# Asking for x one group further ahead in the first stage, and spreading the q and k sums of squares of the second stage over the next block's products

### What is the reference?

```python
def rms_norm(x, w):
    xf = x.astype(jnp.float32)
    y = xf * lax.rsqrt(jnp.mean(xf * xf, axis=-1, keepdims=True) + NORM_EPS)
    return (y * w.astype(jnp.float32)).astype(x.dtype)

def l2norm(x):
    xf = x.astype(jnp.float32)
    return xf * lax.rsqrt(jnp.sum(xf * xf, axis=-1, keepdims=True) + NORM_EPS)
...
    proj = jnp.einsum('ntd,dc->ntc', xn, w_in)
    sb_q, sb_k, sb_v, sb_z, g_qkv, g_z, g_b, g_a = jnp.split(proj, splits, axis=-1)
...
    qkv, new_buf = causal_conv(g_qkv, gdn_buf, conv_w)
    qkv = jax.nn.silu(qkv)
    gq, gk, gv = jnp.split(qkv, [GDN_QK_WIDTH, 2 * GDN_QK_WIDTH], axis=-1)
    gq = l2norm(gq.reshape(n, t, GDN_HEADS, GDN_DK)) * (GDN_DK ** -0.5)
    gk = l2norm(gk.reshape(n, t, GDN_HEADS, GDN_DK))
```

### Which lines change?

In the first stage SP issues `load_x(2)` ahead of the loop, and in iteration j `load_x(j + 3)`, where it issued `load_x(j + 2)` before. The waits of the load and the two places of x are the same.

In the second stage the sums, the roots and the scalings of block n - 2 are handled part by part:

- TensorE gives the sum of part g directly behind item g + 1 of block n; where the block has no such item, behind its last one. So for a k block, sums 0, 1 and 2 stand behind items 1, 2 and 3, and sums 3 and 4 behind item 4.
- VectorE scales part g behind the copy of the same item.
- ScalarE gives the roots of block n - 2 ahead of `w.round` of block n + 3, not behind it, and loads by hand, once for each normalised block, a table set that holds both the logarithm and the exponential.
- In a convolved block `w.subtract` now stands behind the convolution and the scaling.

```diff
             for c in range(4, KC):
                 load_weights(c)
+            load_x(2)
             for j in range(NJ):
-                if j + 2 < NG:
-                    load_x(j + 2)
+                if j + 3 < NG:
+                    load_x(j + 3)
...
+    def sums_behind(n, m):
+
+        if n - 2 not in normed:
+            return []
+        count, last = len(blocks[n - 2][1]), len(blocks[n][1]) - 1
+        return [g for g in range(count) if min(g + 1, last) == m]
...
-                if n - 2 in normed:
-                    sums(n - 2)
+                    for m in sums_behind(n, k - first_item[n]):
+                        sum_of(n - 2, m)
...
             def roots(n):
 
+                nc.scalar.preload_act_table_set("natural_log_exp_and_others")
                 for m, g in enumerate(parts(n)):
...
             for n in range(NBLK):
+                if n - 2 in normed:
+                    roots(n - 2)
                 if n + AHEAD < NBLK:
                     w.round(act, n + AHEAD)
-                if n - 2 in normed:
-                    roots(n - 2)
...
                     for k in ks:
                         copy(n, k, y)
+                        scale_behind(n, k - ks[0])
...
                     copy(n, ks[-1], x[:, H:])
-                    if n + AHEAD < NBLK:
-                        w.subtract(dve, n + AHEAD)
                     dve.drain()
...
                              taps, GDN_TAPS).then_inc(convolved, 1)
                     dve.drain()
-                if n - 2 in normed:
-                    scale(n - 2)
+                    scale_behind(n, len(ks) - 1)
+                    if n + AHEAD < NBLK:
+                        w.subtract(dve, n + AHEAD)
```

More of the change, by code:

```diff
@@ L488, in _, with sum_of @@
             pe.wait_ge(const_set, 2)
[L490 to L498, removed]
+            def sum_of(n, m):
+                k, g = sums_before[n] + m, parts(n)[m]
+                pe.wait_ge(squared, k + 1)
+                if k >= 2:
+                    pe.wait_ge(logs, k - 1)
+                pe.matmul(ss[:, k % 2, 0:g.stop - g.start], ones[:], sq[:, k % 2, 0:g.stop - g.start],
+                          start=True, stop=True).then_inc(summed, 1)
             for n in range(NBLK):
@@ L574, in copy, with scale_behind @@
                                   ).then_inc(copied, 1)
[L576 to L579, removed]
+            def scale_behind(n, m):
+                for at in sums_behind(n, m):
+                    y, _, _ = buffer(n - 2)
+                    k, g = sums_before[n - 2] + at, parts(n - 2)[at]
                     dve.wait_ge(root_set, k + 1)
-                    dve.scalar_tensor_tensor(y[:, g], y[:, g], blocks[n][5], root[:, k % 2, 0:g.stop - g.start],
+                    dve.scalar_tensor_tensor(y[:, g], y[:, g], blocks[n - 2][5], root[:, k % 2, 0:g.stop - g.start],
                                              ALU.mult, ALU.mult).then_inc(scaled, 1)
```

### Where does the old version spend its time?

One profiled execution on the slowest core, in us unless ns is written; L12 is line 12 of the kernel. 1 busy time (PEld: TensorE's weight loads), 2 busy tenths in 40 slices (PEclk: granted clock), 3 DMA queues, 4 the chain that ended last, 5 costly groups with the idle time before them and its releaser, 6 DMA issues. The chain is left out here.

```text
span 1313.3 us, 19104 instructions; the slowest of 8 cores (1273.4 to 1313.3 us)
## 1 busy us (share of the span) xinstructions
PE 1078.3 (82%) x7165; PEld 933.7 (71%) x7165; DVE 604.0 (46%) x1363; ACT 571.1 (43%) x1158; POOL 160.8 (12%) x213
## 2 busy tenths in 40 slices
PE   4777889897997997729999938676876997689996
PEld 4777888796996996726555527554655786689996
DVE  4232325273472562536776743363422343356673
ACT  5444513525327237126767714332533443444443
POOL 4222200000000000011000031215554200000000
PEclk9889899899998998968999959786987997889998
DMA  5323211212221222257000057746557523334551
GB/s 128 109 80 83 80 59 69 69 65 73 69 80 57 69 80 82 93 143 186 1 9 1 1 134 195 204 130 183 149 166 246 185 60 109 108 130 161 177 161 34
DMA packets 125709, 138.49 MB, mean 105 GB/s; under 512 B 44134, under 2 KB 102178, under 8 KB 124082
## 3 DMA queue, kind: packets, MB, share of 16 engines
q1 hardware_dynamic: 114752, 103.03, 27.3%
q0 software_dynamic: 9216, 33.56, 7.5%
q10 hardware_dynamic: 1650, 0.69, 0.2%
HBM read 112.71 MB, written 24.53 MB: 105 GB/s over the span
## 5 line engine op out<-in xcount | busy, mean ns | idle before, releaser
L335 PE MATMUL proj_acc<-xh,proj_w_hi 128*128 128x412 f32 (+2 forms) x400 | 136.1, 340 | 0.0
L337 PE MATMUL proj_acc<-xh,proj_w_lo 128*128 128x412 f32 (+2 forms) x400 | 135.5, 339 | 0.0
L336 PE MATMUL proj_acc<-xl,proj_w_hi 128*128 128x412 f32 (+2 forms) x400 | 135.3, 338 | 0.0
L294 PE MATMUL rows_acc<-rows_hi,xh 128*128 128x260 f32 x272 | 87.2, 321 | 46.8 <-ACT rows_out L252 30.1
L294 PEld LDWEIGHTS rows_acc<-rows_hi,xh 128*128 128x128 f32 x272 | 58.9, 217 | 49.3 <-ACT rows_out L252 31.2
L295 PE MATMUL rows_acc<-rows_hi,xl 128*128 128x260 f32 x272 | 83.8, 308 | 0.0
L296 PE MATMUL rows_acc<-rows_lo,xh 128*128 128x260 f32 x272 | 83.7, 308 | 0.0
L309 DVE SCALAR_TENSOR_TENSOR xl<-rows_x,rows_w,xh 128x128 fp32r<-128x128 f32 (+1 forms) x128 | 42.7, 388 | 82.5 <-ACT xh L215 82.4
L778 PE MATMUL pattn_z<-pattn_sp,consts 128*128 128x264 f32 (+2 forms) x272 | 76.8, 399 | 3.3 <-DVE pattn_sp L900 3.2
L335 PE MATMUL proj_acc<-xh,pw_hi 128*128 128x412 f32 (+2 forms) x208 | 75.5, 363 | 3.4 <-DVE proj_eps L557 3.4
L335 PEld LDWEIGHTS proj_acc<-xh,proj_w_hi 128*128 128x128 f32 x400 | 76.0, 190 | 0.4
(11 more groups left out here) (345 smaller groups left out, 2705.4 us busy)
## 6 DMA issues: line engine op xcount, KB each, us to landing
buf<-in_w_finish SPq DMA_DIRECT2D x48, 512.0 KB, 3.9
tmp_gdn_kv<-proj_y_wide SPq DMA_DIRECT2D x8, 1028.0 KB
raw<-in_w_proj SPq DMA_DIRECT2D x16, 512.0 KB, 5.8
gdn_kv<-tmp_gdn_kv SPq DMA_DIRECT2D x16, 512.0 KB, 5.6
rows_x<-in_x SPq DMA_DIRECT2D x15, 512.0 KB
raw<-in_w_gdn SPq DMA_DIRECT2D x12, 512.0 KB, 3.7
out_vb<-rows_out SPq DMA_DIRECT2D x16, 260.0 KB, 2.3
out_k<-proj_y_wide SPq DMA_DIRECT2D x4, 1028.0 KB
```

Of the source, the lines that this page charges most:

```text
L294: pe.matmul(o, xh[:, c, toks], hi[:, c, cols], start=(c == 0), stop=False)
L335: pe.matmul(out, w_hi(c), x_hi(c), start=(n == 0), stop=False)
L336: pe.matmul(out, w_hi(c), x_lo(c), start=False, stop=False)
L337: mm = pe.matmul(out, w_lo(c), x_hi(c), start=False, stop=(n == KC - 1))
```

### How long did it take before?

| what | us |
|---|---|
| median of 3 runs | 1316.57 |
| lowest and highest run | 1307.2 and 1316.75 |
| the profiled execution | 1315.11 |
| span of its slowest core (core 0), the one read here | 1313.3 |
| spans of all 8 cores | 1273.4 to 1313.3 |
| core 0: first stage | 0 to about 174.9 |
| core 0: second stage | about 174.9 to 571 |
| core 0: the other three stages | about 571 to 1313 |

### What happened to the run time?

Run time went down by 6.8%.

The changed kernel took 1228.7 us in its profiled execution and 1247.7 in the median of four, against 1316.7 before; the ratio is 0.932, with a 95% interval of 0.922 to 0.942. In two of those four the cores of one die were granted a lower mean clock than the others (0.83 in one, 0.88 to 0.91 in the other, beside 0.92 to 0.94), and these took 1292.3 and 1266.7 us; the ratio leaves them out and is over executions of 1216.6 to 1228.7.

The account below looks back on a forecast made before the run. It took core 0's stages, serial between barriers, as bound by TensorE's waits for ScalarE's outputs and squares. 44.8 + 44.0 + 4.4 = 93.2 off 1315.1 gave 1221.9, say 1222 us; range 1206 to 1250.

Parts of the forecast that it names:

- The load of x: First stage: asking for x one iteration earlier brings 15 chunks from 137.5 to 92.7 us, 44.8 us less.
- what is late next is TensorE: 6.18 a chunk: First stage: with x no longer late, TensorE's own matmuls set the pace, 6.18 us for each of 15 chunks.
- 1.8 us to spare at the square: First stage: ScalarE's square that needs GpSimd's reduction has 6.18 - 4.37 = 1.8 us to spare.
- The sums: Second stage, k blocks: 6.72 us where 17.72 stood, 11.0 for each of four heads, 44.0 us less if TensorE nowhere waits.
- two bounds named for the ten records: Second stage, a k block's five sums: ten TensorE records cost at most 3.85 us; some 2 us more gained if they pipeline.
- The end of the list: Second stage's last short blocks: VectorE's wait of 1.93, subtraction of 1.23 and one 1.28 load go, 4.4 us less.
- comes later by a convolution's tail, but TensorE would have waited in any case: End of the list: another block's subtraction comes later, but TensorE would have waited anyway; no cost was added.
- x still sets the pace: First stage rival: each load waits like the longest, 7.6 us a chunk, only 21 us come back: 1243; chance 0.12.
- TensorE still waits for squares: Second stage rival: ScalarE comes late to squares or roots; half of the 44.0 staying gives 1244 us; chance 0.10.
- 0.4 + 1.2 of the estimate: Second stage, k block: sum 0 finds its square with some 0.4 us to spare, growing by about 1.2 as the subtraction moves.
- The clock is granted less: Both stages, rival: unresting TensorE gets a lower clock; gain gone at mean 0.83, 1334 us at 0.80; chance 0.05.
- rule of 13/16: Skill's rule: three cores running dense matmuls take a die to 13/16 clock; by it about 1326 us instead of 1222.

### Why was the prediction right, and where it missed?

**The load of x (44.8 predicted).** 137.5 - 92.7 = 44.8, and 45.6 over the whole first stage. That the two agree to a tenth is partly luck of the starting point: the 92.7 is TensorE's own pace and returned on every core (92.8 to 92.9), but the 137.5 belongs to the one execution that was read. From the 131.6 and 131.4 of the two runs that kept the old loads it would be some 39. The step "what is late next is TensorE: 6.18 a chunk" holds in the timeline and in the run with a third of the products, which also gives ScalarE's own loop, 4.26 where the prediction had worked out 4.37. Of the 1.8 us to spare at the square little shows as idle time in that place (0.5 us behind GpSimd), as ScalarE stands idle later, ahead of the factors.

**The sums (44.0 predicted, 11.0 a head).** The mechanism held at every k block, but the size was a little low. The timeline of TensorE before, from the q sum of the second head to that of the third:

```profile
385.47 0.62 PE L497 MATMUL proj_ss<-proj_sq,proj_ones 128*128 128x272 f32 x2
...
408.38 1.54 PE L497 MATMUL proj_ss<-proj_sq,proj_ones 128*128 128x412 f32 x4
...
426.43 0.29 PE L337 MATMUL proj_acc<-xh,pw_lo 128*128 128x272 f32 x1
...
477.48 0.62 PE L497 MATMUL proj_ss<-proj_sq,proj_ones 128*128 128x272 f32 x2
```

And after, the same two q sums:

```profile
316.88 0.62 PE L504 MATMUL proj_ss<-proj_sq,proj_ones 128*128 128x272 f32 x2
...
397.17 0.62 PE L504 MATMUL proj_ss<-proj_sq,proj_ones 128*128 128x272 f32 x2
```

They were 92.0 us apart and are now 80.3: 11.7 a head. Two bits make up the 0.7. What stays at a k block is 3 x 0.69 for sums 0 to 2, then 4.26 from sum 3 (181.29) to the last matmul of the short block (185.55), 6.3 in all where 6.72 was reckoned: of the two bounds named for the ten records the pipelined one was nearer. And the stretch that went, read at the first head as 17.72, was 426.43 - 408.38 = 18.05 at the third, whose matmuls stayed longer at the lower level. With the first head's 11.4 that is some 46.5 for four.

**The end of the list (4.4 predicted).** This is the step that was mis-sized: it gave 26.6 - 24.9 = 1.7. The prediction added up 1.93 + 1.23 on VectorE ahead of q's convolution and one table load, and said "Both leave the path". They did, but what took their place on it was not in the sum. Three stretches of core 0, from the rows above, show where:

| | before, us | after, us | difference |
|---|---|---|---|
| copy of v's last item to SiLU of v | 5.32 | 4.19 | -1.13 |
| SiLU of v to the rounding of the last weights | 8.04 | 8.63 | +0.59 |
| that rounding to the attention | 13.23 | 12.04 | -1.19 |

The third stretch has one load less, near the 1.28 of the sum. The first gained what the sum had not counted, the subtraction (1.23) out of the way of v's convolution. The second should have lost the 3.2 and grew: ScalarE is ready for the last weights 5.7 us behind the SiLU of v, 2.3 sooner than before, and then waits 2.90 for them. SP asks for them behind the store of v, 2.3 behind the start of v's SiLU in both kernels, and they land 6.3 later; before, ScalarE came to them 5.7 behind the request, held by q until then, and did not wait. The other seven cores of the changed kernel wait 2.2 to 3.1 us there too. So the landing of this load was missing from the sum. From the rounding on, the stage hangs on ScalarE's root of q and its store, for which VectorE's last copy waits (2.73 before):

```profile
473.08 0.44 DVE L581 TENSOR_TENSOR proj_y_short<-proj_acc,rstd 128x272 f32<-128x272 f32 x1 [3.34 <-DMA tmp_gdn_q<-proj_y_short]
```

The prediction also said of the subtraction "comes later by a convolution's tail, but TensorE would have waited in any case". TensorE does wait there, 2.8 us and then 1.4 in place of 7.8, but these waits lie beside this chain; with q ahead of v the 2.8 stays, and the stage is still 3.9 shorter. Which part of these 3.9 is the late weights and which the shorter chain at the end was not separated.

The two misses cancel: 44.8 + 46.5 + 1.7 = 93.0, beside the 93.2 of the sum; the stages read 45.6 + 48.2 = 93.8. The profiled execution is at 1228.7, not 1222, because another core is the slowest in it: core 1 takes 1226.9 - 477.6 = 749.3 us behind the second stage, core 0 743.8, and the kernel before 742.2 on its core 0. The cores' spans differ by 41 us in this one execution, so the sum for one core can't be sharper than that.

**The rivals.** *x still sets the pace*: no; ScalarE waits 7.0 us for it on core 0 and 11.2 on core 1, the most of any core, in the whole stage. On core 0 x now takes 6.1 us from issue to landing in the median, where it took 4.1 in the iteration of the earlier trace rows; the two iterations of 6.18 cover that. *TensorE still waits for squares*: no such row is left, and sum 0 had 1.5 us in hand, near the 0.4 + 1.2 of the estimate; the run with the subtraction back shows that the k blocks don't wait without the 1.2 either. *The clock is granted less*: in the profiled execution, in the windows from 30 to 119 and from 200 to 300 us, TensorE was busy the whole time on all eight cores and the granted clock was 1.00 on each. The Trainium skill, "TensorE: Matmul & The Clock Gate" (Part 1: The HAM clock gate), has the rule of 13/16 that was weighed ahead; by it these windows would show about 0.81, and in this execution the measurement decides against it. The second window on core 0:

```profile
200.00:300.00 100.00, 100.00 (x559) 98.09 (x558) 57.85 (x103) 28.25 (x34) 0.00 (x0) 1.00 0.24 73
```

### What carries over to other kernels?

A request that stands behind the store of the same iteration makes a round trip of the whole loop; asking one iteration earlier with the same two places cost nothing that shows here and gave nearly all of the wait back (65.9 to 7.0 us), until the busiest engine's own work was the pace. Small work that depends on a chain of another engine can be put behind pieces of unrelated work longer than the chain, one by one; here even the expensive chain (with its ten table loads) was hidden then, and making it cheaper changed the stage by 0.9 us. Where a long wait goes, look for what it had covered, above all at the end of a list: a load that lands no sooner stood in its shadow.

### What was not expected of the hardware?

VectorE's eight subtractions of a group take 2.40 us where GpSimd works beside them for only 0.2 us, and 2.91 where it reduces beside them for 1.3 (66.17 to 69.08, beside GpSimd's 64.72 to 67.61):

```profile
66.17 2.91 DVE L310 SCALAR_TENSOR_TENSOR xl<-rows_x,rows_w,xh 128x128 fp32r<-128x128 f32 x8 [0.44 <-ACT xh L216]
...
73.44 2.40 DVE L310 SCALAR_TENSOR_TENSOR xl<-rows_x,rows_w,xh 128x128 fp32r<-128x128 f32 x8 [1.54 <-ACT xh L216]
```

In the kernel before, where none of GpSimd's work falls beside them, 24 such groups on cores 0 and 3 took 2.39 to 2.41 each. The loss was off the path here. That the two are linked was only read from such rows, not tried. The first stage also became alike on all cores: 128.4 to 131.0 us, where before it was 167.0 to 177.6, as each core's own landing of x hardly enters it now (chunks 0 and 15 are 92.8 to 92.9 apart on all cores, where it was 131.6 to 141.4).
